# Phase rotations of the state-space scan moved to GpSimd, a layer norm and a final norm worked by token tiles

### What does this kernel compute?

```python
# first block, after the mixer output y
x = layer_norm(DEEPNORM_ALPHA * x + (1.0 + gt1) * y, ln1_g[l], ln1_b[l])
h = x * (1.0 + sc2) + sh2
y = hierarchical_moe(h, router_w_group[l], ...)      # the router reads h, the experts gather rows of h
x = layer_norm(DEEPNORM_ALPHA * x + (1.0 + gt2) * y, ln2_g[l], ln2_b[l])

# second block, one direction of the scan, per group and state
lam_bar = jnp.exp(lam * dt)
b_bar = ((lam_bar - 1.0) / lam)[..., None] * lax.complex(b_re, b_im)
a = jnp.broadcast_to(lam_bar, (1, s) + lam_bar.shape)
_, states = lax.associative_scan(_ssm_combine, (a, bu), reverse=reverse, axis=1)
y = einsum(states.real, c_re) - einsum(states.imag, c_im)

# end of the second block
def rms_norm_2(x, g):
    y = x * lax.rsqrt(jnp.mean(x * x, axis=-1, keepdims=True) + RMS_EPS)
    return y * g
return rms_norm_2(h, final_norm)
```

### What does the change do?

It has three parts.

In the layer norm, ScalarE normalizes each tile of 128 tokens, VectorE applies the combined gain and offset of norm and modulation (two operations), PE turns the tile at once and ScalarE copies it out, so the separate stage of transposes and GpSimd's addition are gone. The plain gain and bias of the norm on `v` (16 operations of VectorE) move into the router's stage.

At the end, the final norm works on turned token tiles: PE turns, ScalarE squares and sums, VectorE scales out of PSUM, and the store follows by tiles. Two stages become one.

The rotations are built by quads. VectorE builds the first quad's before the state-space stage; GpSimd builds the other three inside it, ahead of its 64 transfers, with a spare quad of the same table as scratch. VectorE waits for each quad's rotations.

```diff
+def stage_norm_features(nc, I, v, nmean, ss, factor, shift, g, b, h_dram, h2T, ident):
+    NB = 4
+    with Stage(nc, "ln1") as s:
+        gain, off = s.sb("gain", [P, D]), s.sb("offset", [P, D])
+        rstd, mr = s.sb("rstd", [P, TT]), s.sb("mean_rstd", [P, TT])
+        h2 = s.sb("h2", [P, NB, D])
+        turned = s.ps("turned", [P, NB, KT, P])
+        par, var_ready, root, r_set, mr_ready, norm, rows_set, off_part, scaled, h_done, ready, took = (s.sem(n) for n in (
+            "par", "var_ready", "root", "r_set", "mr_ready", "norm", "rows_set", "off_part", "scaled", "h_done", "ready", "took"))
+        stored = [s.sem(f"stored{n}") for n in range(NB)]
+        view = h_dram.rearrange("(t p) d -> t p d", p=P)
         block = s.ctx.enter_context(nc.Block())
         @block.sync
         def _(sp):
+            sp.dma_start(g, rows_of(I["ln1_g"])).then_inc(par, 16)
+            sp.dma_start(b, rows_of(I["ln1_b"])).then_inc(par, 16)
             for t in range(TT):
+                sp.wait_ge(h_done, t + 1)
+                sp.dma_start(view[t], h2[:, t % NB]).then_inc(stored[t % NB], 16)
+            for n in range(NB):
+                sp.wait_ge(stored[n], 16 * (TT // NB))
         @block.scalar
         def _(act):
+            def leave(t):
+                act.wait_ge(ready, t + 1)
+                act.copy(h2T[:, :, t * P:(t + 1) * P], turned[:, t % NB]).then_inc(took, 1)
             act.wait_ge(var_ready, 1)
             act.activation(rstd[:], rstd[:], ACT.Sqrt).then_inc(root, 1)
+            act.wait_ge(mr_ready, 1)
+            for t in range(TT):
+                act.activation(v[:, t], v[:, t], ACT.Identity, bias=mr[:, t:t + 1], scale=rstd[:, t:t + 1]).then_inc(norm, 1)
+                if t >= 2:
+                    leave(t - 2)
+            leave(TT - 2)
+            leave(TT - 1)
         @block.vector
         def _(dve):
             dve.tensor_scalar(rstd[:], ss[:], 1.0 / D, LN_EPS, ALU.mult, ALU.add).then_inc(var_ready, 1)
             dve.wait_ge(root, 1)
+            dve.reciprocal(rstd[:], rstd[:]).then_inc(r_set, 1)
+            dve.wait_ge(r_set, 1)
+            dve.tensor_tensor(mr[:], nmean[:], rstd[:], ALU.mult).then_inc(mr_ready, 1)
             dve.wait_ge(par, 32)
+            dve.scalar_tensor_tensor(out=gain[:], in0=factor, scalar=1.0, in1=g, op0=ALU.add, op1=ALU.mult).then_inc(rows_set, 1)
+            dve.scalar_tensor_tensor(out=off[:], in0=factor, scalar=1.0, in1=b, op0=ALU.add, op1=ALU.mult).then_inc(off_part, 1)
+            dve.wait_ge(off_part, 1)
+            dve.tensor_tensor(off[:], off[:], shift, ALU.add).then_inc(rows_set, 1)
+            def scale(t):
+                dve.wait_ge(norm, t + 1)
+                if t >= NB:
+                    dve.wait_ge(ready, t - NB + 1)
+                    dve.wait_ge(stored[t % NB], 16 * (t // NB))
+                dve.tensor_tensor(h2[:, t % NB], v[:, t], gain[:], ALU.mult).then_inc(scaled, 1)
+            dve.wait_ge(rows_set, 2)
+            scale(0)
             for t in range(TT):
+                if t + 1 < TT:
+                    scale(t + 1)
+                dve.wait_ge(scaled, t + 1)
+                dve.tensor_tensor(h2[:, t % NB], h2[:, t % NB], off[:], ALU.add).then_inc(h_done, 1)
+        @block.tensor
+        def _(pe):
+            for t in range(TT):
+                pe.wait_ge(h_done, t + 1)
+                if t >= NB:
+                    pe.wait_ge(took, t - NB + 1)
+                rows = h2[:, t % NB].rearrange("p (c k) -> p k c", k=KT)
+                for k in range(KT):
+                    mm = pe.transpose(turned[:, t % NB, k], rows[:, k], ident)
+                mm.then_inc(ready, 1)
...
             st(dve.memset(one[:], 1.0))
+            for t in range(TT):
+                dve.tensor_tensor(v[:, t], v[:, t], g[:], ALU.mult).then_inc(v_scaled, 1)
+            for t in range(TT):
+                dve.wait_ge(v_scaled, t + 1)
+                dve.tensor_tensor(v[:, t], v[:, t], b[:], ALU.add).then_inc(v_done, 1)
+            dve.wait_ge(v_done, TT)
             dve.wait_ge(lg_ps, 1)
             st(dve.tensor_tensor(lg[:], ps[:, :, 0:NR], bias[:].unsqueeze(1).broadcast_to([P, TT, NR]), ALU.add))
             st(dve.tensor_copy(gl[:, :, 0:NG], lg[:, :, 0:NG]))
...
+def stage_final(nc, hT, gain, ident, out):
+    with Stage(nc, "final") as s:
+        o, junk = s.sb("o", [P, 4, D]), s.sb("junk", [P, 2, D])
+        g = s.sb("gain", [P, D])
+        ss, r = s.sb("ss", [P, TT]), s.sb("r", [P, TT])
         turned = s.ps("turned", [P, 4, D])
+        par, ready, ss_ready, var_ready, root, r_ready, o_ready = (s.sem(n) for n in (
+            "par", "ready", "ss_ready", "var_ready", "root", "r_ready", "o_ready"))
         stored = [s.sem(f"stored{n}") for n in range(4)]
         view = out[0].rearrange("(t p) d -> t p d", p=P)
         block = s.ctx.enter_context(nc.Block())
+        @block.sync
+        def _(sp):
+            sp.dma_start(g[:], rows_of(gain.unsqueeze(0))).then_inc(par, 16)
+            for t in range(TT):
+                sp.wait_ge(o_ready, t + 1)
+                sp.dma_start(view[t], o[:, t % 4]).then_inc(stored[t % 4], 16)
+            for n in range(4):
+                sp.wait_ge(stored[n], 16 * (TT // 4))
         @block.tensor
         def _(pe):
             for t in range(TT):
                 if t >= 4:
+                    pe.wait_ge(o_ready, t - 3)
                 for k in range(KT):
+                    mm = pe.transpose(turned[:, t % 4, k * P:(k + 1) * P], hT[:, k, t * P:(t + 1) * P], ident)
                 mm.then_inc(ready, 1)
         @block.scalar
         def _(act):
+            def deviation(t):
+                act.wait_ge(var_ready, t + 1)
+                act.activation(r[:, t:t + 1], r[:, t:t + 1], ACT.Sqrt).then_inc(root, 1)
+            for t in range(TT):
+                act.wait_ge(ready, t + 1)
+                if t >= 2:
+                    act.wait_ge(ss_ready, t - 1)
+                act.activation(junk[:, t % 2], turned[:, t % 4], ACT.Square, accum_out=ss[:, t:t + 1]).then_inc(ss_ready, 1)
+                if t:
+                    deviation(t - 1)
+            deviation(TT - 1)
         @block.vector
         def _(dve):
+            def variance(t):
+                dve.wait_ge(ss_ready, t + 1)
+                dve.tensor_scalar(r[:, t:t + 1], ss[:, t:t + 1], 1.0 / D, RMS_EPS, ALU.mult, ALU.add).then_inc(var_ready, 1)
+            dve.wait_ge(par, 16)
+            variance(0)
             for t in range(TT):
+                if t + 1 < TT:
+                    variance(t + 1)
+                dve.wait_ge(root, t + 1)
+                dve.reciprocal(r[:, t:t + 1], r[:, t:t + 1]).then_inc(r_ready, 1)
+                dve.wait_ge(r_ready, t + 1)
+                if t >= 4:
+                    dve.wait_ge(stored[t % 4], 16 * (t // 4))
+                dve.scalar_tensor_tensor(out=o[:, t % 4], in0=turned[:, t % 4], scalar=r[:, t:t + 1], in1=g[:],
+                                         op0=ALU.mult, op1=ALU.mult).then_inc(o_ready, 1)
...
+def phasors_of_quad(op, w8, wt, i, spare):
+    d4 = lambda x, a, b: x.rearrange("p c (d g) t -> p c d g t", d=2)[:, :, :, i * PQ:(i + 1) * PQ, a:b]
+    s4 = lambda b: wt[:, :, :, :].rearrange("p c (d g) t -> p c d g t", d=2)[:, :, :, spare * PQ:(spare + 1) * PQ, 0:b]
+    step = w8[:, :, :].rearrange("p c (d g) -> p c d g", d=2)[:, :, :, i * PQ:(i + 1) * PQ].unsqueeze(4)
+    n = 1
+    while n < NCH:
+        old, new, t = d4(wt, 0, n), d4(wt, n, 2 * n), s4(n)
+        b = [step[:, c].broadcast_to([P, 2, PQ, n]) for c in range(2)]
+        complex_product(op, (new[:, 0], new[:, 1]), (old[:, 0], old[:, 1]), (b[0], b[1]), t[:, 0], t[:, 1])
+        n *= 2
+        if n < NCH:
+            re, im, t = step[:, 0], step[:, 1], s4(1)
+            op(t[:, 0], re, re, ALU.mult)
+            op(t[:, 1], im, im, ALU.mult)
+            op(im, re, im, ALU.mult)
+            op(im, im, im, ALU.add)
+            op(re, t[:, 0], t[:, 1], ALU.subtract)
 def stage_phasors(nc, w8, wt):
     with Stage(nc, "phasors") as s:
-        ND = 2 * GP
-        t1, t2 = s.sb("t1", [P, ND, NCH // 2]), s.sb("t2", [P, ND, NCH // 2])
-        sq = s.sb("sq", [P, 2, 2, ND])
         chain = s.sem("chain")
         block = s.ctx.enter_context(nc.Block())
@@ -2885,20 +2957,13 @@
         def _(dve):
             st = Steps(dve, chain)
             op = lambda o, a, b, f: st(dve.tensor_tensor(o, a, b, f))
-            st(dve.memset(wt[:, 0, :, 0], 1.0))
-            st(dve.memset(wt[:, 1, :, 0], 0.0))
-            st(dve.tensor_copy(sq[:, 0], w8[:]))
-            n, cur = 1, 0
-            while n < NCH:
-                b = lambda c: sq[:, cur, c].unsqueeze(2).broadcast_to([P, ND, n])
-                complex_product(op, (wt[:, 0, :, n:2 * n], wt[:, 1, :, n:2 * n]), (wt[:, 0, :, 0:n], wt[:, 1, :, 0:n]),
-                                (b(0), b(1)), t1[:, :, 0:n], t2[:, :, 0:n])
-                a = (sq[:, cur, 0], sq[:, cur, 1])
```

(107 more changed lines are left out.)

### Where does the old version spend its time?

The page is one execution under the profiler, slowest core; times in us unless marked ns, Lnnn a source line. Parts: engine busy times, 40 slices in busy tenths (PEclk is TensorE's granted clock), DMA queues, the critical chain, the costliest instruction groups (busy, mean ns, idle before and its releaser), DMA issues. The chain is left out here.

```text
span 4514.7 us, 42575 instructions
## 1 busy us (share of the span) xinstructions
PE 3729.3 (83%) x16388; PEld 2760.9 (61%) x16388; DVE 1505.6 (33%) x2466; ACT 797.7 (18%) x1189; POOL 895.4 (20%) x562
## 2 busy tenths in 40 slices
PE   5977888665699679998990585998997999989976
PEld 3445777544344368887780353776665788878754
DVE  1124555564111251111216794243001311112244
ACT  0123333310111230000111121233000100001121
POOL 0002222001211122332320302201112332223311
PEclk8998999885799889999995797999998999999988
DMA  5016000330799822111111101111111211121111
GB/s 191 19 27 242 11 10 1 112 104 26 243 365 363 293 75 56 47 47 70 47 42 52 37 17 53 41 36 29 42 42 61 89 47 47 47 75 48 45 39 55
DMA packets 353742, 371.45 MB, mean 82 GB/s; under 512 B 66342, under 2 KB 290869, under 8 KB 353078
## 3 DMA queue, kind: packets, MB, share of 16 engines
q1 hardware_dynamic: 338152, 312.85, 22.1%
q0 software_dynamic: 9792, 35.55, 2.2%
q10 hardware_dynamic: 5648, 20.97, 1.1%
HBM read 302.02 MB, written 64.95 MB: 81 GB/s over the span
## 5 line engine op out<-in xcount | busy, mean ns | idle before, releaser
L2179 PE MATMUL ffn_in_acc<-uT_halves,ffn_in_w_high 128*128 128x512 f32 x1344 | 523.7, 390 | 0.0
L2180 PE MATMUL ffn_in_acc<-hT_halves,ffn_in_w_high 128*128 128x512 f32 x1344 | 522.9, 389 | 0.0
L2124 PE MATMUL ffn_in_acc<-uT_halves,ffn_in_w_halves 128*128 128x512 f32 x1408 | 428.9, 389 | 0.0
L2325 PE MATMUL ffn_out_acc<-uT_halves,ffn_out_w_high 128*128 128x512 f32 x704 | 278.8, 396 | 44.4 <-POOL ffn_out_w_halves L2280 29.6
L2124 PEld LDWEIGHTS ffn_in_acc<-uT_halves,ffn_in_w_halves 128*128 128x128 f32 x1408 | 264.3, 188 | 55.0
L2217 DVE TENSOR_TENSOR ffn_in_scaled<-ffn_in_acc,ffn_in_rms 128x1024 f32<-128x1024 f32 x44 | 53.9, 1224 | 729.5 <-PE ffn_in_acc L2124 729.4
L2179 PEld LDWEIGHTS ffn_in_acc<-uT_halves,ffn_in_w_high 128*128 128x128 f32 x1344 | 252.3, 188 | 52.9 <-issue 0.5
L2180 PEld LDWEIGHTS ffn_in_acc<-hT_halves,ffn_in_w_high 128*128 128x128 f32 x1344 | 252.2, 188 | 52.8 <-issue 0.5
L2326 PE MATMUL ffn_out_acc<-uT_halves,ffn_out_w_high 128*128 128x512 f32 x704 | 277.8, 395 | 0.0
L1565 PE MATMUL moe_gu<-moe_w_gate_up,moe_xT 128*128 128x512 f32 x512 | 228.0, 598 | 2.3 <-ACT moe_xT L1608 2.3
L2329 PE MATMUL ffn_out_acc<-uT_halves,ffn_out_w_halves 128*128 128x512 f32 x704 | 220.3, 394 | 0.0
(11 more groups left out here) (675 smaller groups left out, 6656.3 us busy)
## 6 DMA issues: line engine op xcount, KB each, us to landing
moe_w_gate_up<-in_moe_w_gate_dram SPq DMA_DIRECT2D x32, 1024.0 KB, 7.4
moe_w_gate_up<-in_moe_w_up_dram SPq DMA_DIRECT2D x32, 1024.0 KB, 12.4
moe_w_down<-in_moe_w_down_dram SPq DMA_DIRECT2D x32, 1024.0 KB, 11.0
y_rows<-squares SPq DMA_DIRECT2D x6, 4096.0 KB, 33.8
ffn_in_w<-in_ffn_w_gate_dram SPq DMA_DIRECT2D x44, 512.0 KB, 4.3
ffn_in_w<-in_ffn_w_up_dram SPq DMA_DIRECT2D x44, 512.0 KB, 5.9
ffn_out_w<-in_ffn_w_down_dram SPq DMA_DIRECT2D x44, 512.0 KB
y_rows<-moe_y ACTq DMA_DIRECT2D x32, 512.0 KB, 7.7
```

The lines of the kernel that those rows point to most:

```text
L2124: mm = pe.matmul(acc[:, j, q, cols], ww[:, j, k], src[:, kk, cols], start=first, stop=last)
L2179: pe.matmul(acc[:, j, q, cols], wh[:, j, k], high[:, kk, cols], start=(kk == 0), stop=False)
L2180: pe.matmul(acc[:, j, q, cols], wh[:, j, k], low[:, kk, cols], start=False, stop=False)
L2325: pe.matmul(acc[:, q, cols], wh[:, j, f, o], ah[j][:, f, cols], start=first and f == 0, stop=False, skip_group_check=True)
```

### What were the times without the change?

| quantity | value |
|---|---|
| span in the trace | 4514.7 us |
| PE busy | 3729.3 us (83%) |
| DVE busy | 1505.6 us (33%) |
| ACT busy | 797.7 us (18%) |
| POOL busy | 895.4 us (20%) |
| granted PE clock, whole span | 0.912 |

### What happened to the run time?

Change in run time: -1.5%.

The changed kernel takes 4449.11 us (median of 4 runs, 4447.59 to 4452.29) against 4517.48 us before. The ratio is 0.9849, with a 95% interval of 0.9832 to 0.9866: 68 us less, and the interval is some 7.5 us to either side.

The account below looks back on a forecast made before the run. It took the three places to be bound by chains of VectorE operations between barriers, off PE's matmul stages, so time moved there moves the end: 4517.3 - 40 - 26 - 22 + 48 = 4477 us, range 4450 to 4502.

Parts of the forecast that it names:

- a loss of 26 us: Moving the rotations: 22 us removed on VectorE before the state-space stage, about 48 us come back inside it.
- Layer norm: Norm and transposes: without GpSimd's addition VectorE no longer stands still, ending near 1018 instead of 1058.3 us; 40 us less.
- Final norm: End of kernel: two successive stages pipelined by token tiles, about 1.75 us each after 5.5 us of start; 26 us less.
- Rotations in front: Before the state-space stage: VectorE's 44 us doubling keeps its steps at a quarter of the width; 22 us removed.
- Rotations on GpSimd: State-space stage: GpSimd's time for three quads is added, less what falls into VectorE's gaps; about 48 us more.
- the 71 us: GpSimd's rotations: 18,288 columns at 2.3 ns, 42 us, and a fixed 0.15 us for each of about 216 operations.
- VectorE's 95% busy: State-space stage: VectorE taken as 95% busy, mostly with two-SBUF-operand operations, so GpSimd's time is added to the stage.
- 216 fixed parts: GpSimd's rotations in the state-space stage: a fixed 0.15 us, an estimate, for each of about 216 operations.
- The strongest way to a slower kernel: State-space stage: GpSimd's chain alternates slowly with VectorE, quads wait, transfers end last; over 90 us more, about 4525; slower 0.03.

### Why the prediction had the direction right and the size wrong

The forecast was 4477 us with a range from 4450 to 4502; the changed kernel takes 4449.1 us, 68 us less than before instead of 40, and 1 us under the range. The main cause of the gain is the two norms, 61 of the 68 us. With the rotations put back in front of the state-space stage and both norms kept, the kernel took 4456.3 us, 61 us less than before; with the layer norm's part alone it took 4485.6 us, 32 us less. Moving the rotations adds 6.6 us, by the lengths of the two stretches that it touches. The forecast had put a loss of 26 us there (48 - 22), and that sign was the error.

- Layer norm, forecast 40 us less. The mechanism held: VectorE's chain set the stage, its standstill under GpSimd is gone, and the sixteen operations moved into the router's stage are hidden, since VectorE still waits 9 us for PE there. The size was 35.4 us. The sum took VectorE's sixteen operations as back to back, but VectorE waited for ScalarE four times, 5.5 us in all: ScalarE's order puts the copy of an earlier tile ahead of each further normalizing, so it stood idle for PE before it could go on. (The forecast has every multiplication stretched to 3.24 us; the first of the eight took 1.22.) Some 3 us were lost again in a later stretch with unchanged code, which the sum did not have and for which the cause stays open.
- Where the norm's gain comes from. Only 6.4 us come net from ending the standstill: with the old stages and the addition handed to VectorE, which then has to do it itself, the router's matmuls started 72.1 us after the norm began instead of 78.5, and in the change they start after 43.1.
- Final norm, forecast 26 us less, measured 29.1. The pace per tile was 1.45 us, not 1.75, since VectorE's small operations on one column overlap the end of the wide ones in the trace (one starts at 4436.10 us, the wide one before it ends at 4436.18). That gives 2.4 us; the end of the stores gives 1.6, and a later first tile (6.6 us after the start, not 5.5) takes 1 back.
- Rotations in front, forecast 22 us less, measured 23.9. The doubling steps keep their number and lose width, as argued; the squarings are written shorter as well, so that VectorE has 74 operations instead of 87, which the forecast left out.
- Rotations on GpSimd, forecast 48 us more in the state-space stage, measured 17.3. This is the step that failed, and its 31 us are more than the whole miss of 28. It read: VectorE stands still under GpSimd, so GpSimd's time of some 71 us is added, less what falls into gaps. The parts given for the 71 us add up to 74 (42 + 216 x 0.15), and what falls into gaps was not worked out; VectorE's 95% busy was read from the second half of the stage, while over the whole of it VectorE was busy 189.2 of 229.8 us, or 82%. GpSimd's own time was guessed well all the same (72 to 77 us undisturbed, by the rates of the trace), but it is not what VectorE pays. When the operations of two engines exclude one another, each can be the one that waits, and here GpSimd waited 55 to 60 us and VectorE 20.

The runs show what the 20 us are. Call VectorE's busy time in the stage above that of the kernel before its excess. With GpSimd's widest products left out (12 of 72 operations of a quad, 73% of the columns), the excess fell from 20.1 to 2.6 us and the stage from 247.0 to 229.9, the length of before. With the 30 squarings of 8 columns of each quad left out instead, the excess stayed (24.0 us). So it is nearly only GpSimd's wide operations that hold VectorE up, and the fixed part of an instruction costs little: the 180 narrower ones account for 2.6 us there and 3.8 in the changed kernel, where the forecast had put in 32 us for 216 fixed parts. Within the wide ones the price grows with the columns: in the changed kernel's trace, with each excess put down to the GpSimd operation that it overlaps, it is 0.62 us for each of 512 columns and 0.28 for each of 256. The wide products' 23 to 29 us of column time (13,824 columns at 1.7 to 2.1 ns, an estimate) are not paid in full but with 16 us; a part of them fell beside VectorE's products that read PSUM, which ran at 692 ns before and after.

The Trainium skill states in GPSIMD Engine Reference, Specifications, which of VectorE's instructions are concerned: the SBUF interfaces are shared with VectorE, and contention comes from VectorE instructions with two SBUF inputs or in a two-port mode. The trace agrees: one group of products of two SBUF operands rose from 692 to 831 ns on average, those with one operand in PSUM stayed. The Trainium skill, GPSIMD Engine Reference, Instruction dispatch, puts the floor of a two-input operation at about 2.5 cycles per element; at the 1.2 GHz of its Specifications that is 2.1 ns (an estimate from the page). The trace has 2.1 ns for the additions of two whole operands, but 1.7 ns for the products whose second operand repeats along the columns, which is below that floor; here the measurement decides.

The strongest way to a slower kernel was that quads would wait for GpSimd and that its transfers would end last, for 90 us more. Neither came: the three moved quads were ready at 2518.0, 2568.8 and 2619.6 us and first used at 2558.2, 2620.6 and 2672.0, and the transfers were issued some 20 us before ScalarE's last copy at 2709.1. GpSimd's chain took 150 us where 72 to 77 us of work and 17 us between its operations (216 gaps of 0.08) would have done undisturbed, and it had that time to spare.

### What carries over to other kernels?

Price work moved to GpSimd beside a busy VectorE in two sums. VectorE pays at most the column time of wide operations (here 16 us of some 23 to 29), and only where its own operations read two SBUF operands or copy inside SBUF; GpSimd pays the waits of the narrow ones, so its chain needs slack (here it took 1.6 times its undisturbed length). Where a stage is a chain of one engine between barriers, working by tiles through several engines can give far more than taking GpSimd's additions out of it: here 29 of 35 us.

### What was not expected of the hardware?

Narrow GpSimd operations (up to 128 columns) beside VectorE are almost free for VectorE: 180 of them, without the wide ones, cost it 2.6 us in a stage of 230, while they took 83.7 us on GpSimd. VectorE's copies inside SBUF are held up like its products of two tiles (from 228 to 330 ns on average, 1175 at most). And fewer GpSimd operations of the same total width did not help VectorE: without the squarings its excess was 24.0 us instead of 20.1.
